# A decoder layer on one core: most of the attention moves between the rows of the expert stage, and the convolution becomes multiply-add chains

## The chip, the core and the metric

One core of a Trainium2 chip runs the whole program in one launch. TensorE (PE, matrix products and transposes, with its weight loads shown apart as PEld), VectorE (DVE), ScalarE (ACT), GpSimd (POOL) and SyncE (SP, which only issues transfers) run their own instruction streams and meet at semaphores; the DMA engines move data between DRAM and the on-chip memories SBUF and PSUM. The metric is device time in microseconds, lower is better.

## The reference

One step of a one-layer decoder for a prompt of 1024 tokens and 8 sample rows of one token each. All data are 32-bit floats, D_MODEL is 1024.

```
def mixer_inputs(h, w_in, q_gain, k_gain):
    z = h @ w_in
...
    q = rmsnorm(z[..., :o1].reshape(*lead, N_Q_HEADS, HEAD_DIM), q_gain)
    k = rmsnorm(z[..., o1:o2].reshape(*lead, N_KV_HEADS, HEAD_DIM), k_gain)
    v = z[..., o2:o3].reshape(*lead, N_KV_HEADS, HEAD_DIM)
    glu = z[..., o3:o4] * jax.nn.sigmoid(z[..., o4:])
...
        mixed = jnp.concatenate([att, cvo], axis=-1)
...
def finish(x, mixed, p, w_out, norm_ffn, peer_wq, peer_sub_keys, peer_u, peer_v, norm_ple, w_ple_proj, w_ple_gate):
    x = x + mixed @ w_out
    x = x + peer(rmsnorm(x, norm_ffn), peer_wq, peer_sub_keys, peer_u, peer_v)
    gate = jax.nn.sigmoid(rmsnorm(x, norm_ple) @ w_ple_gate)
    return x + (p @ w_ple_proj) * gate
```

Here `att` is attention of 8 query heads over 2 key heads in a window of 128 positions, and `cvo` a causal depthwise convolution of width 31 over 512 channels, followed by a layer norm and x·sigmoid(x). `peer` picks, for each token, 8 heads x 16 = 128 experts out of 16384 by two rounds of top-16, and adds up w·v over them, with w = g·gelu(u·h). Each expert is a row of 1024 numbers of u and 1024 of v, so every token reads 1 MiB of table rows of its own.

## The kernel before

The program has two blocks, one after the other. SBUF is one `arena`, cut up by name; its areas are used again in the second block.

**`mixer`.** The prompt is 8 tiles of 128 tokens (partitions are tokens), and a ninth tile holds the 8 sample rows. A loop runs over the tiles. Per tile: rms norm, 8 transposes (L730), the gain with the copy out of PSUM (L579), the projection with w_in (`product`, L743: 8 steps of k into banks of 512, 512, 512 and 256 columns of ZB), norms of q and k (L596 to L604), the gated product, attention (scores L766, scale and bias in one pass over 128x2048 L647, exponentials on ACT L482, 16 transposes of the probabilities, mix L814), the convolution, layer norm, the product with w_out (L784) and the residual (L628). The result x1 goes to DRAM, tile by tile. The convolution takes four channel groups per tile; for each, DVE multiplies a sliding window by the 31 taps into a 128x3968 buffer (L634) and sums it along the taps (L635). After the eighth tile come the sample rows, with the caches, and while they run the 7 MiB of the query weights `peer_wq` are loaded (L373) over the place of w_in.

**`experts`.** The tiles are taken again, 8 times 128 expert rows. Row k of a tile is the k-th chosen expert of each of its 128 tokens: POOL issues one indirect gather of 128 x 8 KB (L1099) into a slot of a ring of 8, DVE takes the dot product of the u half with h (L1366; h lies in the PSUM area HP, put there by L1150), ACT makes gelu and weight (L1155, L1158) and a diagonal matrix of the weights (L1165), and the v half is added up, by PE with that diagonal matrix into VA (L1565, four products of 512 columns a row, two passes each), or, for every fifth row and the last one, by DVE into XP, in PSUM as well (L1377). What used the row last frees its slot, and the gather eight rows on waits for it. The dot of row j stands ahead of the DVE addition of row j-2.

```
def by_vector(k):

    return k % 5 == 0 or k == CHOICES - 1
```

Work of other tiles is put between the rows by hand, by row number: the ranking of the next tile (queries, scores, top-16 lists and pairs) through `RANK_AT` and `DELAY`, and the end of the tile before (second norm, `gate_product` L1598, the stores). SP loads and stores in the order of its own list. For tile 0 the ranking stands ahead of the rows, and the rows of a head start as soon as it is ranked. w_ple and w_gate (5 MiB) are loaded as the first rows start.

Of the kernel before, what the change touches and what calls it, by code (L numbers as in the profile page):

```python
# [29 lines left out]
AHEAD = 42136  # L30
# [7 lines left out]
RING = 8  # L38
MAIN_ROWS = 7
# [9 lines left out]
X_AT = 44  # L49

# [40 lines left out]
def by_vector(k):  # L91

    return k % 5 == 0 or k == CHOICES - 1


def v_turn(k):

    return sum(by_vector(i) == by_vector(k) for i in range(k))


PE_ROWS = sum(not by_vector(k) for k in range(CHOICES))
DVE_ROWS = CHOICES - PE_ROWS

# [13 lines left out]
TURN, S_TURN = count_turns()  # L117

# [32 lines left out]
def over_partitions(vector, n):  # L151

    return vector.partition_broadcast(n)


def hymba_step(nc, x_prompt, x_sample, cache_k, cache_v, state_conv, p_prompt, p_sample, norm_mix, w_in,
               q_gain, k_gain, attn_sinks, conv_dw_w, conv_dw_b, conv_ln_g, conv_ln_b, w_out, norm_ffn,
               peer_wq, peer_sub_keys, peer_uv, norm_ple, w_ple_proj, w_ple_gate,
               y_prompt, y_sample, new_k_prompt, new_v_prompt, new_conv_prompt,
               new_k_sample, new_v_sample, new_conv_sample):  # L160
    with ExitStack() as ctx:
        def sb(name, shape, dt=F32):
            return ctx.enter_context(nc.sbuf_tensor(name, shape, dt))

        ident = sb("ident", [P, P])
        eps = sb("eps", [P, 1])
        norm_cols = sb("norm_cols", [P, 2, KD])
        arena = sb("arena", [P, ARENA])
        ahead = carve(arena, 0)
        wq_main = ahead(KD - 1, 2 * PH * P)  # L170
        main_end = ahead.at[0]
        ahead.at[0] = AHEAD

        ranking = dict(
            wq_main=wq_main,
            wq_last=ahead(2 * PH * P),
            hq=ahead(D),
            gain=ahead(D),
            key_rows=ahead(2, P),
            keysT=ahead(2, NKEY),  # L180
            hT=ahead(KD, P),
            small=ahead(16))
        for name in ("wq_in", "rank_rows_in", "xq_landed", "xq_rms", "hn_ready", "hnT_ready", "hT_copied", "keysT_ready",
                     "keysT_copied", "act_rank_step", "dve_rank_step"):
            ranking[name] = ctx.enter_context(nc.semaphore(name))

        x1 = nc.dram_tensor("x1", (NT + 1, P, D), F32, kind="Internal").ap()

        mixer(nc, ident, eps, norm_cols, arena, x1, x_prompt, x_sample, cache_k[0], cache_v[0], state_conv[0],
              norm_mix, w_in[0], q_gain, k_gain, attn_sinks, conv_dw_w[0], conv_dw_b, conv_ln_g, conv_ln_b,  # L190
              w_out[0], norm_ple, new_k_prompt, new_v_prompt, new_conv_prompt, new_k_sample, new_v_sample,
              new_conv_sample, ranking, norm_ffn, peer_wq[0], peer_sub_keys[0])
        experts(nc, ident, eps, norm_cols, arena, main_end, ahead.at[0], x1, p_prompt[0], p_sample[0],
                peer_uv[0], w_ple_proj[0], w_ple_gate[0], ranking, y_prompt, y_sample)


def mixer(nc, ident, eps, norm_cols, arena, x1, x_prompt, x_sample, cache_k, cache_v, state_conv, norm_mix, w_in,
          q_gain, k_gain, attn_sinks, conv_dw_w, conv_dw_b, conv_ln_g, conv_ln_b, w_out, norm_ple,
          new_k_prompt, new_v_prompt, new_conv_prompt, new_k_sample, new_v_sample, new_conv_sample, ranking,
          norm_ffn, peer_wq, sub_keys):  # L200
    wq_main, wq_last, wq_in = ranking["wq_main"], ranking["wq_last"], ranking["wq_in"]
    xq, small = ranking["hq"], ranking["small"]
    with ExitStack() as ctx:  # L203
# [3 lines left out]
        ZB = ctx.enter_context(nc.psum_tensor("ZB", [P, 4 * BANK], F32))  # L207
        TB = ctx.enter_context(nc.psum_tensor("TB", [P, 4 * BANK], F32))

        take = carve(arena, 0)  # L210
        win_w = take(KD, DIN)
        wout_w = take(KD, D)
        x_in = take(D)
        x_res = take(D)
        xn = take(D)
        hT = take(KD, P)
        squares = take(D)
        qk = take(QW + KW)
        vwin = take(2, KW)
        glu = take(CONV)  # L220
        gate = take(CONV)
        kwin = take(WIN)
        qT = take(GROUP, P)
        gluT = take(CT, HIST + P)
        bias = take(HEADS, WIN)
        bias_prev = take(HEADS, P)
        probs = take(HEADS, WIN)
        probsT = take(2 * HEADS, P)
        mixedT = take(KD, P)
        acc = take(CT, P)  # L230
        conv_y = take(CT, P)
        conv_s = take(CT, P)
        chan_rows = take(CONV)
        chan = take(CT, TAPS + 3)
        norm_rows = take(P)
        qg = take(HD)
        kg = take(HD)
        sinks = take(HEADS)
        sink_rows = take(1)
        stat = take(64)  # L240

        s_take = carve(arena, take.at[0])
        sbias = s_take(P + 4)
        new_rows = s_take(P)
        own = s_take(NB)
        new_T = s_take(P)
        take.at[0] = s_take.at[0]
        q_blocks = bias_prev.rearrange("p a b -> p (a b)")[:, 0:NB * 72]
        k_rows = probsT[:, 0:8, :]
        v_rows = probsT[:, 8:16, :]  # L250
        keysT = bias.rearrange("p a b -> p (a b)")[:, 0:NB * SKEYS].rearrange("p (b k) -> p b k", k=SKEYS)
        st_rows = probs.rearrange("p a b -> p (a b)")[:, 0:2 * CONV].rearrange("p (g c) -> p g c", g=2)
        hist = hT.rearrange("p a b -> p (a b)")[:, 0:CT * NB * TAPS].rearrange("p (c b j) -> p c b j", c=CT, b=NB)
        prod = squares[:, 0:CT * NB * TAPS].rearrange("p (c b j) -> p c b j", c=CT, b=NB)
        assert take.at[0] <= ARENA, take.at[0]
        s_qT = TB[:, 0:QW].rearrange("p (i t) -> p i t", t=P)

        ssq, rms, rstd = stat[:, 0:1], stat[:, 1:2], stat[:, 2:3]
        ss10, rms10, rstd10 = stat[:, 3:13], stat[:, 13:23], stat[:, 23:33]
        top, ntop, esink = stat[:, 33:41], stat[:, 41:49], stat[:, 49:57]  # L260
        more = take(64)
        den, rden = more[:, 0:8], more[:, 8:16]
        bn6, mv, rms_c, rstd_c, dsink = more[:, 16:22], more[:, 22:24], more[:, 24:25], more[:, 25:26], more[:, 26:34]
        assert take.at[0] <= AHEAD, take.at[0]
        products = arena[:, ARENA - P * TAPS:ARENA].rearrange("p (t j) -> p t j", j=TAPS)

# [12 lines left out]
        ln_ready, lnT_ready, cy_ready, mix_ready, o_ready, x1_ready = (sem(n) for n in ("ln_ready", "lnT_ready", "conv_affine_ready", "mixed_ready", "w_out_ready", "x1_ready"))
        tail_stored, samples_in, outs_stored, copied_over = sem("prompt_tail_stored"), sem("samples_in"), sem("outs_stored"), sem("caches_copied")  # L280
# [19 lines left out]
        def _(sp):  # L300
# [1419 lines left out]
```

## Time and profile before

| what | us |
|---|---|
| time, median of 3 runs | 3262.18 (3260.56 to 3264.61) |
| the profiled execution, its span | 3266.6 |
| DVE busy in it | 2543.8 (78%) |
| PE busy in it | 2643.6 (81%) |
| dot of the first expert row starts | 582.53 |
| moved by the DMA engines | 1140.53 MB, mean 349 GB/s |

The span is the profiled execution's own time from first to last instruction; it lies 4.4 us (0.13%) above the median. The busy shares are averages over two blocks that are limited by different things, so they are to be read by stretch. The rows are shown below.

### The profile page before, as it was taken

The numbers are of one execution on the slowest core, as the hardware profiler recorded it, in microseconds if no ns is written. First come the engines' busy times: TensorE is split into PE (matmuls) and PEld (weight loads), VectorE is DVE, ScalarE is ACT, GpSimd is POOL, SyncE is SP. The second block draws the span as 40 slices with busy tenths as digits, with TensorE's granted clock in tenths as the row PEclk, the third lists the DMA queues.
The fourth block names the chain that finished last, engine by engine and source line by source line (L and its number), as shares of the span: only waits on it lengthen the run. The fifth ranks groups of instructions, "written<-read, shape, count | busy, mean of one in ns | idle before, by whom it ended". The sixth has DMA issues, their size and how long they took to land.

```text
span 3266.6 us, 27633 instructions
## 1 busy us (share of the span) xinstructions
PE 2643.6 (81%) x8042; PEld 1294.4 (40%) x8042; DVE 2543.8 (78%) x4886; ACT 1262.1 (39%) x3582; POOL 1002.4 (31%) x1072
## 2 busy tenths in 40 slices
PE   6899898778887878787878887788788877878988
PEld 3555444434433433344334433443344333434422
DVE  4889984898876887688868886888688868886555
ACT  2332333344343434333443444344434443444333
POOL 1000000333333333333333333343333333333232
PEclk8999998899998999989999999999989988998889
DMA  6000004999999999999999999999999999999996
GB/s 208 20 32 26 26 29 150 419 409 420 420 420 420 418 416 415 420 408 416 415 420 412 412 416 419 415 408 419 419 412 416 412 420 414 414 411 416 365 382 259
DMA packets 168790, 1140.53 MB, mean 349 GB/s; under 512 B 21241, under 2 KB 24937, under 8 KB 35521
## 3 DMA queue, kind: packets, MB, share of 16 engines
q0 software_dynamic: 148608, 1082.20, 80.5%
q1 hardware_dynamic: 20040, 56.71, 4.9%
q8 instruction: 57, 0.93, 0.1%
q14 instruction: 85, 0.69, 0.1%
HBM read 1129.65 MB, written 10.69 MB: 349 GB/s over the span
## 4 chain that ended last, share of the span: by engine, by line
DMA 34%; PE 22%; DVE 17%; ACT 6%; issue 4%; POOL 0%; ACTq 0%; DVEq 0%; POOLq 0%
DMA arena<-in_peer_uv_dram,arena 34%; PE VA L1565 16%; DVE arena L1366 7%; DVE XP L1377 2%; DVE arena L1297 2%; PE QB L1598 2%; PE QB L1545 2%; DVE arena L1294 2%; ACT arena L1165 1%; ACT L1155 1%; DVE arena L1301 1%; ACT arena L1158 1%; PE QB L1662 1%; ACT L1144 1%; ACT arena L1155 1%
## 5 line engine op out<-in xcount | busy, mean ns | idle before, releaser
L1565 PE MATMUL VA<-arena 128*128 128x512 f32 x3232 | 1683.7, 661 | 526.7 <-ACT arena L1165 524.9
L1366 DVE CUSTOM_DVE_ANT_0 arena<-arena,HP 128x1024 f32<-128x1024 f32 x1024 | 1232.2, 1218 | 502.6 <-DMA arena<-in_peer_uv_dram,arena 493.5
L1099 POOL DMA_INDIRECT arena<-in_peer_uv_dram,arena x1032 | 981.0, 951 | 1691.9 <-PE VA L1565 931.1
L1565 PEld LDWEIGHTS VA<-arena 128*128 128x128 f32 x3232 | 624.0, 206 | 1426.0 <-ACT arena L1165 798.1
L1155 ACT ACTIVATE arena<-arena 128x1 f32<-128x1 f32 x1024 | 206.3, 201 | 1378.6 <-DVE arena L1366 1364.9
L1165 ACT ACTIVATE arena<-ident,arena 128x128 f32<-128x128 f32 x808 | 324.3, 401 | 76.8 <-ACT arena L1158 2.6
L1158 ACT ACTIVATE arena<-arena 128x1 f32<-128x1 f32 x1024 | 301.5, 294 | 33.3
L1545 PEld LDWEIGHTS QB<-arena 128*128 128x128 f32 x2048 | 254.3, 196 | 63.7 <-issue 63.7
L1377 DVE SCALAR_TENSOR_TENSOR XP<-arena,XP 128x1024 f32<-128x1024 f32 x200 | 256.8, 1284 | 16.7 <-ACT arena L1158 16.7
L1545 PE MATMUL QB<-arena 128*128 128x128 f32 x2048 | 253.6, 279 | 2.6 <-PEq L203 2.6
L743 PE MATMUL ZB<-arena 128*128 128x512 f32 (+3 forms) x576 | 225.2, 547 | 12.3 <-DVE arena L579 12.3
L743 PEld LDWEIGHTS ZB<-arena 128*128 128x128 f32 (+1 forms) x576 | 102.9, 181 | 125.2 <-issue 107.0
L427 POOL COPY arena<-arena 128x1024 f32<-128x1024 f32 x8 | 8.3, 1040 | 445.5 <-DVE arena L652 445.5
L784 PE MATMUL ZB<-arena 128*128 128x512 f32 (+1 forms) x288 | 141.1, 643 | 0.0
L635 DVE TENSOR_REDUCE arena<-arena 128x128 f32<-128x3968 f32 x32 | 137.1, 4286 | 1.1
L1598 PE MATMUL QB<-arena 128*128 128x512 f32 (+1 forms) x288 | 136.5, 603 | 1.3 <-DVE arena L1437 1.3
L634 DVE TENSOR_TENSOR arena<-arena 128x3968 f32<-128x3968 f32 x32 | 137.1, 4286 | 0.3
L1294 DVE MAX8 arena<-arena 128x8 f32<-128x128 f32 (+1 forms) x388 | 118.6, 332 | 14.8 <-ACT arena L1137 7.9
L1297 DVE FIND_INDEX8 arena<-arena 128x8 uint32<-128x128 f32 (+1 forms) x388 | 124.8, 329 | 0.0
L730 PE MATMUL TB<-ident,arena 128*128 128x128 f32 (+5 forms) x270 | 43.9, 310 | 56.6 <-DVE arena L618 24.8
L1366 DVE DVE_READ_ACCUMULATOR2_ANT arena<- 128x1 f32 x1024 | 84.2, 82 | 0.0
L784 PEld LDWEIGHTS ZB<-arena 128*128 128x128 f32 (+1 forms) x288 | 54.6, 197 | 71.4 <-issue 71.3
(213 smaller groups left out, 1611.5 us busy)
## 6 DMA issues: line engine op xcount, KB each, us to landing
arena<-in_peer_uv_dram,arena POOLq DMA_INDIRECT x1032, 13.1
arena<-x SPq DMA_DIRECT2D x17, 512.0 KB, 7.9
arena<-in_x_prompt_dram SPq DMA_DIRECT2D x16, 512.0 KB
arena<-in_peer_wq_dram SPq DMA_DIRECT2D x8, 1024.0 KB, 14.8
arena<-in_w_in_dram SPq DMA_DIRECT2D x8, 896.0 KB, 12.8
x<-arena SPq DMA_DIRECT2D x8, 512.0 KB
arena<-in_w_ple_gate_dram SPq DMA_DIRECT2D x1, 4096.0 KB, 27.3
out_dram<-arena SPq DMA_DIRECT2D x7, 512.0 KB
```

The costliest lines, as they stand in the source:

```text
L743: return nc.tensor.matmul(ZB[0:R, cols], hT[:, k, 0:R], win_w[:, k, cols], start=(k == 0), stop=(k == KD - 1))
L784: last = nc.tensor.matmul(ZB[0:R, (first_bank + c) * BANK:(first_bank + c + 1) * BANK], mixedT[:, k, 0:R], wout_w[:, k, c * BANK:(c + 1) * ...
L1099: nc.gpsimd.indirect_dma_start(rows[slot(turn)], None, peer_uv, bass.IndirectOffsetOnAxis(ap=index, axis=0)).then_inc(landed[slot(turn)], 16)
L1155: steps.link(nc.scalar.activation(dot, dot, ACT.Gelu))
L1158: nc.scalar.activation(dot, dot, ACT.Copy, scale=gates[:, t % 2, k:k + 1]).then_inc(weights_ready, 1)
L1165: nc.scalar.activation(diag[:, n % DIAGS, :], ident[:, :], ACT.Copy, scale=dot).then_inc(diag_ready, 1)
L1297: last = nc.vector.max_index(out_i[:, m, part8], out[:, m, part8], values[:, m, :])
L1366: nc.vector.tensor_tensor_reduce(out=u_row(turn), in0=u_row(turn), in1=HP[:, :], scale=1.0, scalar=0.0, op0=ALU.mult, op1=ALU.add, accum_o ...
L1377: nc.vector.scalar_tensor_tensor(out=xf if k == CHOICES - 1 else XP[:, :], in0=v_row(turn), scalar=weight, in1=XP[:, :], op0=ALU.mult, op1 ...
L1545: last = nc.tensor.matmul(QB[:, at:at + P], wq[k][:, m * P:(m + 1) * P], hT[:, k, :], start=(k == 0), stop=(k == KD - 1))
L1565: last = nc.tensor.matmul(VA[:, c:c + BANK], diag[:, n % DIAGS, :], v_row(turn)[:, c:c + BANK], start=v_turn(k) == 0, stop=v_turn(k) == PE ...
L1598: last = nc.tensor.matmul(QB[0:R, c:c + BANK], x2T[:, k, 0:R], w_gate[:, k, c:c + BANK], start=(k == 0), stop=(k == KD - 1))
```

## The change

The two blocks become one, in three stretches.

*The prologue* takes steps i = 0 to 8 (8 is the sample tile). Step i projects tile i, with the pieces of other tiles put between its four banks; only tiles 0 and 1 get their attention and w_out here (`EARLY` = 2). q, k, v and the convolution's output of the other tiles are stored to DRAM (`q_spill`, `k_spill`, `v_spill`, `c_spill`). The convolution works on pairs of tiles: for each of 4 channel groups and 31 taps one DVE instruction over 128x256 multiplies by the tap and adds, 124 to a pair, 62 of them in each step from step 2 on, and the last 62 behind the loop. Each waits for the one four before it, which wrote the same channel group. norm_mix is multiplied into w_in once.

*Between prologue and rows* stand the sample rows' attention and the ranking of the first head of tile 0.

*The expert rows.* Attention and w_out of tiles 2 to 7 take 37 rows each, from row 2 on, through tile 0 and tile 1, to row 224 (counted over both); then w_out of the sample rows, to row 234. SP loads a tile's q, k, v, convolution output and x, and stores its x1. PSUM areas QB, OB and AB are used by this work, so h of tiles 0 and 1 lies in SBUF (`h_rows`), and the sums of the DVE additions of tiles 0 to 2 too (`x_sums`). The ring has 6 slots through tiles 0 to 2, then 8. In tiles 0 and 1 DVE takes every fourth row, not every fifth (33 rows of 128, not 27). w_gate and w_ple are loaded once w_out is done, at about row 236; the end of tile 0 and of tile 1 moves into tile 2. Tiles 3 to 7 are as before.

```
+EARLY = 2
+PAIR = 2 * P
+TAP_OPS = CT * TAPS
+HALF_OPS = TAP_OPS // 2
+
+FIRST_RING, RING = 6, 8
+RING_TILES = 3
+HP_TILES = 2
+XP_TILES = 3
+
+BG_FIRST, BG_STEP = 2, 37
+WO_CONV_AT = (1, 3, 5, 7, 10, 12, 16, 18)
+WO_ATT_AT = (28, 28, 30, 30, 32, 32, 34, 34)
+BG_AT = dict(scores0=0, soft0=2, exp0=4, den0=6, norm0=7, turn0=9, turn_copy0=10, mix0=12, mix_copy0=13,
+             scores1=14, soft1=16, exp1=18, den1=20, norm1=21, turn1=23, turn_copy1=24, mix1=26, mix_copy1=27, residual=36)
...
-def by_vector(k):
...
-    return k % 5 == 0 or k == CHOICES - 1
...
+def by_vector(t, k):
+
+    return k % (4 if t < 2 else 5) == 0 or k == CHOICES - 1
...
+def slot(turn):
+
+    return turn % FIRST_RING if turn < FIRST_TURNS else (turn - FIRST_TURNS) % RING
...
-            def conv_chunk(c, steps):
-
-                line = gluT[:, c, 0:P]
-                windows = bass.AP(tensor=line.tensor, offset=line.offset, ap=[list(line.ap[0]), [1, P], [1, TAPS]])
-                steps.link(TT(products, windows, chan[:, c, 0:TAPS].unsqueeze(1).to_broadcast([P, P, TAPS]), ALU.mult))
-                steps.link(nc.vector.tensor_reduce(acc[:, c, :], products, AX.X, ALU.add))
...
+                for m in range(first, first + n):
+                    j, c = divmod(m, CT)
+                    if j == 0:
+                        nc.vector.tensor_scalar(out[:, c, :], line[:, c, 0:PAIR], chan[:, c, 0:1], chan[:, c, TAPS:TAPS + 1],
+                                                ALU.mult, ALU.add).then_inc(conv_step, 1)
+                    else:
+                        dve.wait_ge(conv_step, p * TAP_OPS + m - CT + 1)
+                        STT(out=out[:, c, :], in0=line[:, c, j:j + PAIR], scalar=chan[:, c, j:j + 1], in1=out[:, c, :],
+                            op0=ALU.mult, op1=ALU.add).then_inc(conv_step, 1)
...
+        def h_of(t):
+            return h_rows if t < HP_TILES else AB[:, :]
+
+        def sums_of(t):
+            return x_sums if t < XP_TILES else OB[:, :]
...
+            for i in range(1, NT + 1):
+                project(i, 0)
+                turn_glu(i - 1)
+                if i >= 5:
+                    conv_back(i - 5)
...
+                project(i, 1)
+                if i >= 4:
+                    conv_to_tokens(i - 4)
...
+                project(i, 2)
+                if i < SAMPLE:
+                    turn_x(i + 1)
...
+                project(i, 3)
+                turn_qk(i)
```

## Rows read from the trace of the kernel before

**Rows 1.** The page: DMA in 40 slices of the span, and one costly group.

```profile
DMA  6000004999999999999999999999999999999996
GB/s 208 20 32 26 26 29 150 419 409 420 420 420 420 418 416 415 420 408 416 415 420 412 412 416 419 415 408 419 419 412 416 412 420 414 414 411 416 365 382 259
...
L1565 PE MATMUL VA<-arena 128*128 128x512 f32 x3232 | 1683.7, 661 | 526.7 <-ACT arena L1165 524.9
```

**Rows 2.** Busy time by stretch: length, PE, PEld, DVE, ACT, POOL, PEclk, DMA, GB/s.

```profile
400.00:500.00 100.00, 93.94 (x333) 44.97 (x331) 90.06 (x53) 27.36 (x65) 3.61 (x4) 0.97 0.10 32
582.50:908.90 326.40, 260.18 (x851) 133.89 (x852) 292.21 (x731) 131.98 (x396) 119.19 (x125) 0.91 1.01 417
908.90:1236.65 327.75, 259.64 (x751) 123.75 (x750) 260.71 (x564) 133.15 (x395) 121.41 (x129) 0.92 1.01 417
```

**Rows 3.** Groups by line on DVE, 908.9 to 1236.65: busy, mean ns, idle before.

```profile
L1366 DVE CUSTOM_DVE_ANT_0 arena<-arena,HP 128x1024 f32<-128x1024 f32 x128 | 154.1, 1218 | 62.2 <-DMA arena<-in_peer_uv_dram,arena 61.1
L1377 DVE SCALAR_TENSOR_TENSOR XP<-arena,XP 128x1024 f32<-128x1024 f32 x26 | 33.4, 1284 | 0.0
```

**Rows 4.** Timeline, starts of four events: start, duration.

```profile
17.14 26.00 PE L743 MATMUL ZB<-arena 128*128 128x512 f32 x64 [1.32 <-DVE arena L579]
...
499.36 0.69 ACT L446 ACTIVATE arena<-ZB 8x640 f32<-8x640 f32 x1 [2.47 <-PE ZB L743]
...
571.50 1.14 POOL L1099 DMA_INDIRECT arena<-in_peer_uv_dram,arena  x1 [16.27 <-DVE arena L1348]
...
582.53 1.22 DVE L1366 CUSTOM_DVE_ANT_0 arena<-arena,HP 128x1024 f32<-128x1024 f32 x1
```

**Rows 5.** Groups by line and shape, 0 to 575: busy, mean ns, idle before.

```profile
L743 PE MATMUL ZB<-arena 128*128 128x512 f32 x384 | 172.3, 603 | 12.3 <-DVE arena L579 12.3
L635 DVE TENSOR_REDUCE arena<-arena 128x128 f32<-128x3968 f32 x32 | 137.1, 4286 | 1.1
L634 DVE TENSOR_TENSOR arena<-arena 128x3968 f32<-128x3968 f32 x32 | 137.1, 4286 | 0.3
L784 PE MATMUL ZB<-arena 128*128 128x512 f32 x256 | 125.0, 640 | 0.0
L730 PE MATMUL TB<-ident,arena 128*128 128x128 f32 x242 | 39.3, 310 | 44.3 <-DVE arena L618 22.3 <-DVE arena L602 12.6 <-DVE arena L663 8.9
L743 PE MATMUL ZB<-arena 128*128 128x256 f32 x128 | 30.8, 385 | 0.0
L814 PE MATMUL TB<-arena 128*64 128x128 f32 x256 | 26.6, 276 | 0.0
L766 PE MATMUL TB<-arena 64*128 64x256 f32 x128 | 26.4, 422 | 0.0
L647 DVE SCALAR_TENSOR_TENSOR arena<-TB,arena 128x2048 f32<-128x2048 f32 x8 | 18.3, 2291 | 2.9 <-DVE arena L635 2.9
L628 DVE TENSOR_TENSOR arena<-ZB,arena 128x1024 f32<-128x1024 f32 x8 | 9.8, 1221 | 15.7 <-PE ZB L784 15.7
```

**Rows 6.** Timeline on DVE: two operations in a row.

```profile
47.04 0.28 DVE L602 TENSOR_TENSOR arena<-arena 128x128 f32<-128x128 f32 x1
47.24 0.68 DVE L604 TENSOR_TENSOR arena<-ZB,arena 128x512 f32<-128x512 f32 x1
```

**Rows 7.** Timeline: gathers beside DVE operations with two SBUF inputs.

```profile
579.16 0.94 POOL L1099 DMA_INDIRECT arena<-in_peer_uv_dram,arena  x1 [0.30 <-issue]
579.25 0.42 DVE L1343 TENSOR_TENSOR arena<-arena 128x256 f32<-128x256 f32 x1
...
988.94 1.22 DVE L1445 TENSOR_TENSOR arena<-arena 128x1024 f32<-128x1024 f32 x1
989.24 1.73 POOL L1099 DMA_INDIRECT arena<-in_peer_uv_dram,arena  x1 [0.78 <-PE VA L1565]
```

**Rows 8.** The gather's own line: count, minimum, median, maximum, first and last start.

```profile
L1099 POOL DMA_INDIRECT arena<-in_peer_uv_dram,arena x1032: 932/936/1954, 571.5 to 3227.2; - x172
...
DMA to landing us min/median/max: 5.4/13.1/23.5
```

More of the change, by code:

```diff
@@ L117, with count_slots @@
 TURN, S_TURN = count_turns()
+FIRST_TURNS = RING_TILES * CHOICES
+def slot(turn):
+    return turn % FIRST_RING if turn < FIRST_TURNS else (turn - FIRST_TURNS) % RING
+def count_slots():
+    before, last, landings, seen = {}, {}, {}, {}
+    for turn in range(NT * CHOICES + NB):
+        s = slot(turn)
+        before[turn], last[s] = last.get(s), turn
+        seen[s] = seen.get(s, 0) + 1
+        landings[turn] = seen[s]
+    return before, landings
+BEFORE, LANDINGS = count_slots()
 class Chain:
@@ L197, in mixer, with rows_of @@
[L197 to L202, printed above, removed]
+def rows_of(t):
+    return NB if t == SAMPLE else P
@@ L913, in experts @@
+        wq_main = take(KD - 1, 2 * PH * P)
+        wq_last = take(2 * PH * P)
+        w_gate = take(KD, D)
+        hq, gain = take(D), take(D)
+        key_rows, keysT = take(2, P), take(2, NKEY)
+        hT = take(KD, P)
+        small = take(16)
+        smalls_at = take.at[0]
         q_sb = take(MOST_LISTS, P)
@@ new lines, in _ @@
+            last.then_inc(sample_act, 1)
+            conv_affine(5)
+            take_queries(0, 0)
+            take_scores(0, 0)
+            conv_root(6)
+            rows64 = HEADS * NB
+            act.wait_ge(*sm_ready)
+            steps.link(nc.scalar.activation(s_probs, s_probs, ACT.Exp, bias=sntop[0:rows64, :], accum_out=sden[0:rows64, :]))
+            nc.scalar.activation(sesink[0:rows64, :], sdsink[0:rows64, :], ACT.Exp).then_inc(sample_act, 1)
+            conv_affine(6)
+            exponentials(0, 0)
@@ new lines, in att_den, with residual @@
+            def att_den(b, kv):
+                dve.wait_ge(e_ready, 2 * b + kv + 1)
+                steps.link(TT(aden, aden, aesink, ALU.add))
+                nc.vector.reciprocal(arden, aden).then_inc(r_ready, 1)
+            def residual(b):
+                R = rows_of(b)
+                out = AB if b < EARLY else OB
+                dve.wait_ge(o_ready, b + 1)
+                dve.wait_ge(res_in, (b + 1) * 16)
+                TT(x_res[0:R, :], out[0:R, :], x_res[0:R, :], ALU.add).then_inc(x1_ready, 1)
@@ new lines, in _ @@
+            last.then_inc(sample_pe, 1)
+            conv_back(5)
+            pe.wait_ge(wq_in, KD * 16)
+            pe.wait_ge(qk_ready, SAMPLE + 1)
+            pe.wait_ge(v_ready, SAMPLE + 1)
+            for a in range(2):
+                query(0, 0, a)
+            key_scores(0, 0)
+            pe.wait_ge(*hist_ready)
+            for b in range(NB):
+                last = nc.tensor.matmul(VA[0:rows64, 0:SKEYS], q_blocks[:, b * rows64:(b + 1) * rows64], s_keysT[:, b, :],
+                                        start=(b == 0), stop=(b == NB - 1))
@@ new lines, in _ @@
+            last.then_inc(sample_pe, 1)
+            conv_to_tokens(6)
+            conv_back(6)
+            pe.wait_ge(*sp_ready)
+            transpose(VA[:, BANK:BANK + rows64], s_probs[:, 0:P], rows64)
+            transpose(VA[:, BANK + P:BANK + P + rows64], new_rows[0:rows64, :], rows64).then_inc(sample_pe, 1)
+            conv_to_tokens(7)
+            for a in range(2):
+                query(0, 1, a)
+            pe.wait_ge(*spT_copied)
+            out = VA[:, 0:rows64]
+            nc.tensor.matmul(out, v_out[0:NB, :], new_T[0:NB, 0:rows64], start=True, stop=False)
```

2252 lines of the change are left out of this document (1356 added, 896 removed).

## The prediction

> **What bounds the kernel now.** I read the slices of the page first. The DMA line splits the run in two: nearly nothing for the first six slices, then 9s to the end at some 415 GB/s [rows 1]. So an average over the run says nothing, and the stretches have to be read apart. In the first one (400 to 500 us) PE is busy 94 of 100 us, DVE 90, DMA 10% [rows 2]: two engines that both have nearly no gap, so time is won there only by taking work off both. In the expert rows DMA is at its full share in tile 0 and in tile 1 (each stretch of the second and third row runs from the first row of one tile to that of the next), with 417 GB/s, while PE has 66 and 68 us to spare and DVE 34 and 67 [rows 2]. The groups by line say the same from the other side: of the 67 us that DVE idles in tile 1, 61 are ended by a gather's landing [rows 3]. A tile thus costs what its 128 MiB of table rows cost, 134.2 MB / 417 GB/s = 322 us of 327.75. The timeline gives the joint: the last projection is taken at 499.4, the first gather goes out at 571.5, the first dot starts at 582.5 [rows 4]. All in all: 582.5 us ahead of the rows, eight tiles, a tail that the change leaves alone. The change takes work out of the first term and puts it under the first tiles, where DMA sets the pace and is full.
>
> **The prologue, DVE.** Removed are 32 + 32 passes over 128x3968, 274 us [rows 5]. Added are 4 pairs x 124 = 496 multiply-adds over 128x256, a shape the trace does not show. Two sizes of one plain operation, 3968 columns in 4286 ns and 1024 in 1221 [rows 5], give 1.041 ns per column; the multiply-add of 1024 columns takes 1284 [rows 3], so 256 columns take 1284 - 768 x 1.041 = 484 ns. Where one operation does not need the one before, the next starts 0.08 us ahead of its end (47.04 + 0.28 against 47.24) [rows 6], and here each needs only the fourth before it. So start to start I take 0.40 us, 198 us in all; the other end is the full 0.484, 240 us. The Trainium skill speaks for that end: "VectorE: DVE Perf Modes", section "The DRAIN you can't avoid", has the next operation wait until the pipe is empty; by it the sum would be 240 and the first dot some 20 us later; the trace's overlap speaks against it, and I go by the trace.
>
> **The prologue, steps.** On DVE a step costs 62 x 0.40 = 24.8 plus norms, gated product and layer norm, estimated as six passes like 0.68 and four like 0.28 [rows 6], 5.2: 30. On PE it costs the projection, (172.3 + 30.8)/8 = 25.4, some 25 transposes at 39.3/242 = 0.16, 4.1, and the wait for the scaled tile, 12.3/8 = 1.5 [rows 5]: 31. A tile's attention and w_out on PE are (26.6 + 26.4)/8 + 16 x 0.16 + 125/8 = 24.8 [rows 5], on DVE 8.8 (four passes of 256 columns, a maximum over 1024 and small ones for each key head, 3.8 twice, and the residual, 1.22). Two tiles of it lie in steps 2 to 8. Step 0's projection ends as before, at 17.1 + 26 = 43 [rows 4]; the next one, 31 more, and the sigmoid and copies, estimated at 12, put the first complete pair at 86. Steps 2 to 7 are six of 31 on PE with some 35 of attention, 221; on DVE 197; the two trade places from step to step, and I take 230 (35 to 42 a step). Step 8 then starts at 316, its projection ends at 351, DVE's last 62 multiply-adds and norms at 382. The 7 MiB of query weights, 17.6 us at 417 GB/s [rows 2], load from 351 on and hide under that; without that cover they would cost up to 18. Sample attention, its convolution and the ranking of the first head are what is late next: an estimated 25 us on DVE and ACT (the same road with the sample's w_out takes 72 now, 499.4 to 571.5 [rows 4]). First gather at 407.5, first dot 11 later [rows 4], about 419. Gain 582.5 - 419 = 163; bounds 405 and 445, 177 and 137.
>
> **Tile 0.** 126 rows carry 3.4 of the six moved tiles. Each brings q, k, v, convolution, x and the store of x1, 1.835 MB, so 6.2 MB, 15 us at 417 GB/s: DMA 326.4 + 15 = 341. DVE had 292.2 [rows 2]; six more of its additions at 1.284 [rows 3] and 3.4 x 8.8 give 330, in bursts of 3.8 us. PE had 260.2 [rows 2], gives up six rows of four products at 0.661 [rows 1] = 16 at most, gets 3.4 x 24.8 = 84: 328, at a granted clock of 0.91. Three engines at 96% or more of 341, joined by a ring of six slots, do not hide each other wholly. All hidden is 341; all of DVE's 38 us on top is 326.4 + 15 + 38 = 379. I take the middle, 360: +34.
>
> **Tiles 1 and 2.** Tile 1: 2.6 moved tiles and the 5.2 MB of w_gate and w_ple, 10 MB, 24 us: DMA 352; DVE 260.7 + 8 + 23 = 292 has room [rows 2], so I add only 8 for the coupling: 360, +32 (bounds 352 and 382). Tile 2 gets tile 0's late end, some 25 us of PE and its loads, where both have room: +10 (3 to 20). From tile 3 on nothing. SP's list waits for each store in order, but its loads are a tile ahead, 37 rows or 95 us, so I cost it at nothing; if a load is late, the row loop stops for it, which is in the 379.
>
> **The sum.** 3266.6 - 163 + 34 + 32 + 10 = 3180 against the profiled span; that execution lies 4.4 above the median, so 3176.
>
> **h and the sums in SBUF.** A pass over 128x1024 with both inputs in SBUF takes 1.22 [rows 7], as the dot with PSUM does (1.218 [rows 3]): nothing by itself. But a gather that began inside such a pass took 1.73 instead of 0.94, and a pass that began inside a gather took its usual 0.42 [rows 7]. So POOL pays, up to 0.8 us; its row is then 0.94 + 0.30 + 0.79 = 2.03, under the 2.56 that a row has: latency, not pace. The Trainium skill, "SBUF — State Buffer", section "Who interferes with whom", lets such a pass and GpSimd's reads exclude each other, whoever comes first, so that the dots would wait too; the longer gather agrees, the pass at 579.25 does not. That dots wait for a gather in progress is a rival of its own: a gather fills 0.94 of a row's 2.56 us [rows 7], a dot that meets one waits half of it, 0.17 us on the mean, 44 us over the 256 dots of two tiles if none of it is hidden: 3220.
>
> **The rivals.**
> *Engines take turns in the prologue.* If multiply-adds take 0.484 each, or PE's pieces and DVE's wait for one another at 42 to 47 us a step, the first dot comes at 440 to 470, so 3200 to 3230, with tiles near their upper bounds 3250. For it: the tight coupling now, 94 and 90% [rows 2]; against it: the order is looser, since DVE always has multiply-adds to do.
> *Dots wait for gathers:* 3220, as worked out above.
> *All is hidden down to DMA:* tiles 341, 352, 331, first dot at 405: 3266.6 - 177 + 42 - 4.4 = 3127. For it: DMA is at its full share now with the other engines at 80 to 90%.
> *Slower: the short ring sets the pace.* A DVE addition comes two rows behind its dot, so of six slots four rows remain for the round: landing, dot 1.22, addition 1.28, gather and its issue 1.24, about 0.4 of signals, L + 4.2 in all, so (L + 4.2)/4 per row. At the shortest landing, 5.4 us [rows 8], this is 2.4 us, just under 2.56. The whole gain is gone when three tiles grow by 163/3 = 54 us each, to 2.98 us a row, at L = 7.7. The median landing is 13.1 [rows 8], but with eight deep queueing is in it. At 3.1 us a row it is 3262 + 44 = 3306. For it: rows of this size beside bursts of other loads; against it: fewer gathers in flight land faster each.
>
> **How the numbers follow.** Forecast 0.53, own range 3140 to 3215; turns in the prologue 0.14; waiting dots 0.06; all hidden 0.10; slower 0.13; gains and losses equal within 0.2% (6.5 us, what a measurement of this kernel tells from no change) 0.04. So faster 0.83, same 0.04, slower 0.13. The range leaves out the last two and little else: 3115 to 3250.
>
> **What would show it.** Right: first dot near 419; multiply-adds 0.40 apart; steps of 35 to 42 us; tiles of about 360, 360, 338 and then 328; DVE busy near 330 in tile 0, its waits there still ended by landings. Wrong: multiply-adds 0.48 apart or a first dot past 445; a DMA share well under 1 in tiles 0 to 2 with gathers released by additions (the ring); dots longer than 1.22 (the port); tiles past 380.

## The result, and the profile after

The changed kernel took 3229.27 us (median of 4 runs, 3223.72 to 3231.49) against 3263.39 (3260.56 to 3269.48) for the kernel before beside it: ratio 0.9891, 95% interval 0.9877 to 0.9905, 34 us won. The forecast was 3176, 86 us won. The time lies inside the range and the sign is right, but less than half of the forecast gain came. The profiled execution has a span of 3228.7.

The page, the slices that answer to [rows 1], and the group of the multiply-adds:

```profile
DMA  7101379999999999999999999999999999999996
GB/s 238 41 31 55 121 291 352 372 365 365 401 378 369 391 405 396 406 400 394 419 419 419 418 419 419 414 414 412 419 415 413 408 420 420 411 414 415 382 380 265
...
L1348 DVE SCALAR_TENSOR_TENSOR arena<-arena 128x256 f32<-128x256 f32 x480 | 192.8, 478 | 0.0
```

The gathers of table rows start in the sixth slice, not in the eighth; but for the next 13 slices the 9s of the DMA line stand over 352 to 406 GB/s, where slices 8 to 20 had 408 to 420 before [rows 1]. The time that was won ahead of the rows is partly given back there. The starts (first gather, copy of h, first dot; the first and last stand for the kernel before in [rows 4]):

```profile
404.70 1.14 POOL L847 DMA_INDIRECT arena<-in_peer_uv_dram,arena  x1 [117.87 <-PE VA L2055]
...
421.58 1.06 ACT L1076 ACTIVATE arena<-arena 128x1024 f32<-128x1024 f32 x1
...
425.55 1.22 DVE L1592 CUSTOM_DVE_ANT_0 arena<-arena 128x1024 f32<-128x1024 f32 x1
```

The first dot starts 157.0 us sooner than before (582.5). Busy time by stretch, each stretch from the first dot of a tile to that of the next, tiles 0 to 2 and, on its own cut, tile 3 (columns as in [rows 2]):

```profile
425.50:812.40 386.90, 328.90 (x1191) 179.48 (x1189) 329.22 (x812) 187.65 (x512) 148.10 (x127) 0.94 0.93 356
812.40:1192.20 379.80, 307.67 (x944) 149.44 (x944) 286.16 (x620) 160.24 (x463) 150.53 (x130) 0.91 0.98 387
1192.20:1535.30 343.10, 279.89 (x808) 133.21 (x808) 264.11 (x569) 142.91 (x406) 122.26 (x128) 0.93 1.00 400
...
1532.00:1860.00 328.00, 257.64 (x748) 123.95 (x748) 261.63 (x564) 133.23 (x395) 123.96 (x130) 0.92 1.01 419
```

From first dot to first dot the same tiles took 329.5, 327.9, 328.4 and 328.2 us before. So the account is: 157.0 won ahead of the rows; 57.4 lost in tile 0, 51.9 in tile 1, 14.7 in tile 2; 5 won behind it; net 38 between the two profiled executions. Tiles 0 and 1 are the question. In tile 0 neither DVE (329 of 387) nor PE (329) nor DMA (0.93) is full, and in tile 1 DVE is 43 us less busy than in tile 0 and the tile takes nearly as long. The waits of DVE, four rows of tile 0 and then one of tile 1 (us in total, times, longest):

```profile
DVE arena L1592 <- DMA arena<-in_peer_uv_dram,arena: 36.8, 31, 3.2
DVE arena L1386 <- PE AB L1883: 4.0, 1, 4.0
DVE arena L1605 <- ACT arena L1127: 3.7, 2, 3.1
DVE arena L1602 <- ACT arena L1127: 3.2, 1, 3.2
...
DVE arena L1592 <- DMA arena<-in_peer_uv_dram,arena: 86.7, 64, 4.7
```

DVE still waits for landings, though DMA moves less than it could. The gathers of tile 0, on POOL and then in the DMA view (median us from issue to landing):

```profile
L847 POOL DMA_INDIRECT arena<-in_peer_uv_dram,arena x127 | 148.3, 1167 | 239.9 <-PE VA L2100 121.8 <-DVE arena L1605 93.4 <-issue 15.9
...
arena<-in_peer_uv_dram,arena POOLq DMA_INDIRECT x127, 8.6
```

and tile 0 before, the same two views:

```profile
L1099 POOL DMA_INDIRECT arena<-in_peer_uv_dram,arena x127 | 121.6, 958 | 209.0 <-PE VA L1565 103.6 <-DVE XP L1377 81.8 <-issue 13.1
...
arena<-in_peer_uv_dram,arena POOLq DMA_INDIRECT x127, 12.0
```

A gather lands sooner after its issue than before (8.6 us against 12.0), so it does not come late for a slower transfer: it is issued late. 215 of the 240 us that POOL idles ahead of its gathers are ended by an addition, which frees a slot. They were 185 of 209 before, with eight slots, so this row alone does not price the ring; the experiments do.

### The profile page after: what moved, and what is told of

Its sections match the earlier page's. It is cut to its first block, busy times and chain, and to the rows that moved or that the text cites. A ratio compares the mean times of both kernels' runs of the same rounds, so it can differ in the third digit from the quotient of the medians.

```text
span 3228.7 us, 28068 instructions
## 1 busy us (share of the span) xinstructions
PE 2606.7 (81%) x7994; PEld 1282.1 (40%) x7994; DVE 2452.0 (76%) x5377; ACT 1343.0 (42%) x3702; POOL 1067.4 (33%) x1067
## 4 chain that ended last, share of the span: by engine, by line
DMA 34%; PE 29%; DVE 21%; ACT 8%; issue 6%; POOL 2%; SPq 1%; ACTq 0%; DVEq 0%; POOLq 0%
DMA arena<-in_peer_uv_dram,arena 33%; PE VA L2100 16%; DVE arena L1592 6%; DVE arena L1348 3%; PE QB L2002 3%; PE QB L2155 2%; DVE arena L1463 2%; DVE arena L1605 2%; DVE arena L1460 2%; PE VA L1790 2%; ACT arena L1134 1%; ACT L1124 1%; POOL arena L847 1%; DVE OB L1605 1%; DVE arena L1467 1%
## 5 line engine op out<-in xcount | busy, mean ns | idle before, releaser
L847 POOL DMA_INDIRECT arena<-in_peer_uv_dram,arena x1032 | 1040.5, 1008 | 1866.4 <-PE VA L2100 943.7
L1592 DVE CUSTOM_DVE_ANT_0 arena<-arena,AB 128x1024 f32<-128x1024 f32 x768 | 926.1, 1219 | 426.1 <-DMA arena<-in_peer_uv_dram,arena 418.9
L1592 DVE CUSTOM_DVE_ANT_0 arena<-arena 128x1024 f32<-128x1024 f32 x256 | 309.7, 1223 | 125.0 <-DMA arena<-in_peer_uv_dram,arena 123.5
L1348 DVE SCALAR_TENSOR_TENSOR arena<-arena 128x256 f32<-128x256 f32 x480 | 192.8, 478 | 0.0
L1605 DVE SCALAR_TENSOR_TENSOR OB<-arena,OB 128x1024 f32<-128x1024 f32 x125 | 160.5, 1284 | 11.8 <-ACT arena L1127 11.8
L1790 PE MATMUL VA<-arena 128*128 128x512 f32 (+1 forms) x288 | 133.6, 615 | 0.0
L1605 DVE SCALAR_TENSOR_TENSOR arena<-arena 128x1024 f32<-128x1024 f32 x90 | 115.4, 1282 | 4.4 <-ACT arena L1127 4.3
L1790 PE MATMUL QB<-arena 128*128 128x512 f32 (+3 forms) x288 | 99.9, 498 | 1.1 <-ACT arena L882 1.1
L1907 PE MATMUL OB<-arena 128*128 128x512 f32 x192 | 95.8, 601 | 0.4 <-DMA arena<-c_spill 0.4
L1772 PE MATMUL OB<-ident,arena 128*128 128x128 f32 (+2 forms) x243 | 38.5, 297 | 60.8 <-DVE arena L1363 24.6
```

Of the source, the lines that this page charges most:

```text
L847: nc.gpsimd.indirect_dma_start(rows[slot(turn)], None, peer_uv, bass.IndirectOffsetOnAxis(ap=index, axis=0)).then_inc(landed[slot(turn)], 16)
L1348: STT(out=out[:, c, :], in0=line[:, c, j:j + PAIR], scalar=chan[:, c, j:j + 1], in1=out[:, c, :], op0=ALU.mult, op1=ALU.add).then_inc(conv ...
L1592: nc.vector.tensor_tensor_reduce(out=u_row(turn), in0=u_row(turn), in1=h_of(t), scale=1.0, scalar=0.0, op0=ALU.mult, op1=ALU.add, accum_ou ...
L1605: STT(out=xf if k == CHOICES - 1 else total, in0=v_row(turn), scalar=weight, in1=total, op0=ALU.mult, op1=ALU.add).then_inc(vd_used, 1)
L1790: return nc.tensor.matmul(ZC(c, R, n), x_hT[t % 2][:, k, 0:R], win_w[:, k, cols:cols + n], start=(k == 0), stop=(k == KD - 1))
```

## The experiments

Lengths are in us, tiles from first dot to first dot, all from the profile of the run; the changed kernel has 386.9, 379.8, 343.1 and then 327.8 (mean of tiles 3 to 6). Times of a single run each, save the last two (median of 4); the tiles are always those of one execution.

| run | time | first dot | tile 0 | tile 1 | tile 2 |
|---|---|---|---|---|---|
| slots6_all | 3326.5 | 428.0 | 389.6 | 378.6 | 343.4 |
| slots5_first | 3356.3 | 427.0 | 423.0 | 422.1 | 387.9 |
| no_background | 3200.5 | 436.8 | 358.3 | 362.7 | 346.7 |
| loads_cut | 3222.9 | 427.5 | 386.1 | 377.0 | 341.6 |
| fifth_row | 3241.4 | 426.6 | 389.4 | 383.6 | 350.1 |
| no_background_fifth | 3202.3 | 435.4 | 360.8 | 369.4 | 343.4 |
| add_sooner | 3230.2 | 426.1 | 389.5 | 374.9 | 343.3 |
| soft_split | 3255.3 | 428.4 | 397.8 | 380.9 | 346.0 |
| no_background_h_psum | 3189.0 | 431.9 | 355.7 | 356.0 | 350.0 |
| slots6_h_sbuf | 3373.8 | 425.7 | 388.2 | 380.1 | 353.9 |
| dve_cut | 3219.0 | 428.2 | 379.0 | 377.7 | 344.3 |
| act_cut | 3231.0 | 431.9 | 384.8 | 379.2 | 342.7 |
| pe_cut | 3242.0 | 428.7 | 383.6 | 377.8 | 350.2 |
| engines_cut | 3203.1 | 428.0 | 363.5 | 374.7 | 341.9 |
| transfers_cut | 3228.7 | 432.9 | 385.1 | 371.3 | 345.9 |
| h_psum | 3239.2 | 425.6 | 385.5 | 389.7 | 349.3 |
| h_psum_slots7 | 3217.8 | 427.9 | 376.2 | 371.7 | 350.8 |

How far a tile scatters from run to run can be read from the table. Tiles 0 to 2 of `slots6_all` run the changed kernel's own code and differ from it by 2.7, 1.2 and 0.3 us. The code of tile 2 is left as it is by `loads_cut` and by `pe_cut`, and it took 341.6 and 350.2. So a difference below some 8 us in one tile of one run is not clear of the scatter.

The theory was RING: six slots, not the bytes, set the pace of tiles 0 to 2. Its rivals were LOAD (the moved work fills the engines) and DMA (its transfers slow the gathers).

**The number of slots.** Six for all tiles, then five in the first three:

```
-    return turn % FIRST_RING if turn < FIRST_TURNS else (turn - FIRST_TURNS) % RING
+    return turn % FIRST_RING
```

> The ring of six slots is kept through all tiles, nothing else changes. Theory RING (a slot is held about 15.5 us per row in tile 2, 2.68 us a row for six of them, so six slots are short even without moved work): the quiet tiles 3 to 6 grow from 328 to about 342 us each, the run ends near 3290. Theories LOAD (the moved work fills the engines) and DMA (the moved work's transfers slow the gathers): tiles 3 to 6 stay at 328, the run at 3229.

```
-    return turn % FIRST_RING if turn < FIRST_TURNS else (turn - FIRST_TURNS) % RING
+    return turn % (FIRST_RING - 1) if turn < FIRST_TURNS else (turn - FIRST_TURNS) % RING
```

> Tiles 0 to 2 run on five slots in place of six, nothing else changes. Theory RING: the pace of tiles 0 to 2 follows the number of slots, a slot held 16 to 17 us over five is 3.2 to 3.4 us a row, tiles 0 and 1 become 410 to 435 us, tile 2 about 380, the run 3320 to 3380. Theory LOAD: the engines' work is the same, tiles 0 and 1 stay within 10 us, the run near 3240. Theory DMA: the same as LOAD, since the bytes are the same.

By stretch, tiles 3 to 6 on six slots:

```profile
1539.60:1887.70 348.10, 260.16 (x750) 124.27 (x750) 261.33 (x565) 133.38 (x394) 121.85 (x129) 0.93 0.99 393
1887.70:2227.70 340.00, 259.67 (x750) 123.20 (x750) 261.46 (x565) 133.15 (x394) 120.98 (x128) 0.92 0.99 399
2227.70:2572.80 345.10, 263.95 (x750) 127.31 (x750) 261.70 (x564) 133.12 (x394) 121.22 (x128) 0.91 0.99 395
2572.80:2920.20 347.40, 263.17 (x750) 124.93 (x750) 261.30 (x565) 133.16 (x394) 120.88 (x128) 0.91 0.99 392
```

Nothing but the ring differs: the engines' busy times are those of tile 3 above, and the mean tile is 345.2 (342 expected), 17.4 more than 327.8. The run's own time missed the 3290 by 36 us, since tile 7 and the end behind it grew too, by 17 and 5 us. That is 2.70 us a row, with a median landing of 8.7 us (the DMA view of the second of these stretches, copied below), where eight slots have 13.1 [rows 8].

```profile
arena<-in_peer_uv_dram,arena POOLq DMA_INDIRECT x128, 8.7
```

And with five slots, tiles 0 to 2:

```profile
427.00:850.00 423.00, 342.21 (x1196) 182.44 (x1194) 331.06 (x812) 189.18 (x512) 147.44 (x127) 0.92 0.86 323
850.00:1272.10 422.10, 323.64 (x944) 153.25 (x944) 286.50 (x620) 161.89 (x463) 151.73 (x129) 0.88 0.91 349
1272.10:1660.00 387.90, 298.00 (x808) 140.63 (x808) 266.29 (x568) 143.56 (x406) 122.38 (x128) 0.88 0.93 352
```

36, 42 and 45 us more, with the same work, as RING had it. RING stands; LOAD and DMA alone do not.

**Without the moved work.** In `no_background` the stages are never issued, and SP copies x to x1 ahead of the rows; in `loads_cut` the loads fetch one partition:

```
-        if BG_FIRST + (b - EARLY) * BG_STEP + BG_AT[stage] == t * CHOICES + j:
+        if False:
...
-    for b in range(EARLY, NT):
+    for b in range(NT, NT):
...
+            for b in range(EARLY, NT):
+                sp.dma_start(x1[b], x_prompt[0, b * P:(b + 1) * P, :]).then_inc(x1_copied, 16)
```

> Attention, w_out and residual of prompt tiles 2 to 7 are left out with their loads and stores (x1 of these tiles is a copy of x made in the prologue); six slots, h and sums in SBUF, every fourth row to DVE stay. Theory RING: six slots alone cost about 12 us a tile, so tiles 0 and 1 come to 340 to 345, the run near 3150. Theory LOAD or DMA: with the work gone tiles 0 and 1 go back to 328 or a little less in tile 0, the run near 3125.

```
-                sp.dma_start(aqT, q_spill[b]).then_inc(aq_in, 16)
+                R = P if b <= EARLY else 1
+                sp.dma_start(aqT[0:R], q_spill[b][0:R]).then_inc(aq_in, 16)
```

> For tiles 3 to 7 the loads of q, k, v, the convolution and x fetch one partition in place of 128, so the engines do all the work on old data; the stores of x1 stay. Theory DMA: most of the 57 and 53 us of tiles 0 and 1 is the price of these transfers and goes, tiles 345 to 355, the run 3170 to 3190. Theory LOAD and theory RING: at most the bytes go, 1.3 MB a moved tile, 3 us each; tiles 0 and 1 shrink by 5 to 10 us each, the run 3210 to 3225.

The moved work costs 386.9 - 358.3 = 28.6 us in tile 0 and 379.8 - 362.7 = 17.1 in tile 1, about half as much as is lost there. Its loads give back 0.8 and 2.8 when they are cut, no more than the scatter: theory DMA, which had most of the loss in them, falls. But without the moved work tiles 0 and 1 are still 13 and 17 us longer than the 345.2 of quiet tiles on six slots. That is more than RING had for them (340 to 345), and the run's 3200.5 is 50 us past its 3150.

**DVE's rows and passes.** Four runs that each take something off DVE or shorten a slot's stay:

```
-    return k % (4 if t < 2 else 5) == 0 or k == CHOICES - 1
+    return k % 5 == 0 or k == CHOICES - 1
```

> In tiles 0 and 1 DVE adds every fifth row as in the others, not every fourth; the moved work stays. Quiet tiles with six slots took 2.70 us a row, tiles 0 and 1 without moved work 2.80 and 2.83, with it 3.02 and 2.97. Theory QUARTER (a row that DVE adds holds its slot some 2.4 us longer than one that PE adds, so more of them make a short ring shorter): tiles 0 and 1 shrink by 10 to 17 us each, the run 3195 to 3210. Theory PORT (h and the sums in SBUF slow dots or gathers): nothing is won there, PE gets 12.5 us more a tile, the run 3229 to 3245. Theory LOAD (PE is the engine that is full): 3240 or more.

> The kernel without the moved work (attention, w_out and residual of prompt tiles 2 to 7 left out), with every fifth row to DVE in tiles 0 and 1. Theory QUARTER: tiles 0 and 1 come to the 2.70 us a row of quiet tiles with six slots, 345 us, the run near 3170 (3200 with every fourth). Theory PORT: they stay at 2.80 to 2.83, the run at 3195 to 3205.

```
-                    if j >= 2 and by_vector(t, j - 2):
-                        add_row(t, j - 2)
+                    if j and by_vector(t, j - 1):
+                        add_row(t, j - 1)
```

> DVE adds row j-1 behind the dot of row j, not row j-2, in all tiles; all work stays. Theory RING: the slot of a DVE row is free one row, some 2.5 us, sooner, on a quarter of the rows 0.6 us of a mean 17.7, so 3% of the pace while six slots set it: tiles 0 to 2 shrink by 8 to 12 us each, the others, which DMA sets, by nothing; the run 3195 to 3210. Theory LOAD: no change, or longer by waits of DVE for weights that are not ready: 3229 to 3250.

```
-BG_AT = dict(scores0=0, soft0=2, exp0=4,
+BG_AT = dict(scores0=0, softa0=1, softb0=2, softc0=3, exp0=4,
```

> The scale-and-bias passes and the maximum of the moved attention, 3.8 us in one row, are spread over three rows (two passes, two passes, the maximum); all work stays. Theory BURST (the moved work costs 28 and 17 us in tiles 0 and 1 because it comes in bursts that six slots cannot bridge): a third to a half of it goes, the run 3207 to 3220. Theory LOAD (the sum of the work counts, not its grain): 3225 to 3232.

QUARTER falls in both runs: with every fifth row tiles 0 and 1 are 2 to 7 us longer, with the moved work and without, where 10 to 17 us less were expected. `add_sooner` is a miss for RING as I had put it: DVE's rows are added a row sooner, and tiles 0 to 2 shrink by 2 us in all, where 24 to 36 were expected. What DVE waits less for landings in tile 0 it waits more for weights:

```profile
DVE arena L1592 <- DMA arena<-in_peer_uv_dram,arena: 27.6, 22, 3.1
DVE arena L1605 <- ACT arena L1127: 11.9, 8, 4.3
DVE arena L1602 <- ACT arena L1127: 4.8, 1, 4.8
DVE arena L1386 <- PE AB L1883: 4.5, 2, 4.3
```

Against the changed kernel's rows above, 9 us less for landings (36.8 to 27.6) are 10 us more for weights (6.9 to 16.7). `soft_split` does not answer its question: the first passes stand one row sooner now, when the scores that they read are not done yet, and DVE waits for PE there, 12.5 us in place of 4.0. So BURST was not tested:

```profile
DVE arena L1389 <- PE AB L1892: 12.5, 5, 6.0
```

**h in SBUF.** First h of tiles 0 and 1 in PSUM, without the moved work (`HP_TILES = 0`), then h in SBUF in all tiles, on six slots (`HP_TILES = NT`):

> The kernel without the moved work, with h of tiles 0 and 1 in PSUM in place of SBUF (every fourth row to DVE, sums in SBUF, six slots stay). It took 3200.5 us with h in SBUF, 2.80 and 2.83 us a row. Theory PORT (with h in SBUF a dot has two SBUF inputs and a gather that meets it takes longer): tiles 0 and 1 come to the 2.70 us of quiet tiles with six slots, 345 us, the run to 3165 to 3178. Theory QUARTER or any other: 3195 to 3205.

> Six slots through all tiles, as in the run that took 3326.5 us, and h in SBUF through all tiles. Theory PORT: the quiet tiles 3 to 6 grow from 345 to 356 to 362 us each, the run to 3380 to 3410. Without PORT: 3320 to 3333.

PORT is right in kind and was sized too high. The gathers of tile 0 without the moved work, h in SBUF and then h in PSUM (groups by line on POOL: busy, mean):

```profile
L838 POOL DMA_INDIRECT arena<-in_peer_uv_dram,arena x127 | 150.7, 1186 | 208.8 <-DVE arena L1596 105.9 <-PE VA L2091 72.7 <-issue 21.1
```

```profile
L838 POOL DMA_INDIRECT arena<-in_peer_uv_dram,arena x127 | 120.4, 948 | 236.4 <-DVE arena L1597 114.6 <-PE VA L2092 95.1 <-issue 17.3
```

A gather takes 0.24 us more on the mean, while the dots of the same two stretches take 1.222 and 1.218. The tiles give 2.6 and 6.7 us for it without the moved work, which is within the scatter; in quiet tiles on six slots h in SBUF costs 10.5, 8.8, 15.1, 4.5 and 4.4 us (tiles 2 to 6), 8.7 on the mean, all five the same way, where 11 to 17 were expected. The Trainium skill, "SBUF — State Buffer", section "Who interferes with whom", names this pair, and has whoever comes second wait; the longer gather agrees, a longer dot is not in these rows.

**Which engine.** The moved work's instructions on one engine are cut to 8 columns, then on all three, then its transfers alone (part of PE's cut is shown):

```
-                for i in range(GROUP):
+                for i in range(GROUP if b < EARLY else 1):
+                    C = WIN if b < EARLY else 8
```

> The moved work's DVE passes are cut to 8 columns (scale and bias, maximum, residual), its PE, ACT and transfers stay. The moved work as a whole costs tile 0 28 us (3.02 against 2.80 a row) and tile 1 17 us (2.97 against 2.83). Theory DVE (DVE, 327 of 387 us busy in tile 0, loses dots to the 3.8 us passes): most of the 45 us goes, the run 3185 to 3200. If PE or ACT carries it: 3215 to 3230.

> The moved work's ACT passes are cut to 8 columns and its exponentials are copies, so that no table is loaded for them either; PE, DVE and transfers stay. Theory ACT (a row's gelu and weight wait behind 5.5 us of exponentials and two table loads, and the row holds its slot meanwhile): most of the 45 us goes, the run 3185 to 3200. If PE or DVE carries it: 3215 to 3230.

> The moved work's PE products and transposes are cut to 8 columns or to one; DVE, ACT and transfers stay. Theory PE (a row's addition waits behind 25 us of products a tile, and the row holds its slot meanwhile; PE is 329 of 387 us busy in tile 0): most of the 45 us goes, the run 3185 to 3200. If DVE or ACT carries it: 3215 to 3230.

> All three cuts at once: the moved work's passes on DVE, ACT and PE are 8 columns wide, its transfers and the order of its waits stay whole. Each cut alone gave 8, 2 and 3 us in tile 0 and about 2 in tile 1, of 28 and 17. Theory TOGETHER (the engines wait for each other, so cutting one moves the wait to the next): tiles 0 and 1 come to 2.80 to 2.85 us a row, the run 3185 to 3200. Theory TRANSFERS (the stores of x1 and loads carry it): tiles 0 and 1 stay at 2.90 to 2.95, the run 3210 to 3220.

> All transfers of the moved work, stores of x1 among them, are cut to one partition (x1 of tiles 2 to 7 is a copy of x made ahead of the rows); the engines do all of the moved work. Cutting the loads alone gave 1 and 3 us in tiles 0 and 1. Theory TRANSFERS: tiles 0 and 1 come to 2.80 to 2.88 us a row, 12 us or more each. Theory TOGETHER: 2.93 to 3.02, at most 5 us each. The first dot comes some 5 to 10 us later for the copies.

Alone the cuts of DVE, ACT and PE give 7.9, 2.1 and 3.3 us in tile 0, 13 in sum and each within the scatter (PE's own products ran slower in `pe_cut`, see the last section); together they give 23.4 of the 28.6. By stretch, tiles 0 and 1 with the three cut:

```profile
428.00:791.50 363.50, 272.76 (x1000) 151.00 (x998) 310.45 (x792) 139.02 (x428) 148.27 (x127) 0.92 0.96 379
791.50:1166.20 374.70, 278.50 (x815) 134.86 (x815) 272.05 (x605) 125.67 (x403) 152.01 (x129) 0.87 0.99 392
```

and with the transfers cut:

```profile
432.90:818.00 385.10, 327.10 (x1194) 178.75 (x1192) 329.05 (x813) 188.30 (x512) 149.81 (x127) 0.95 0.90 348
818.00:1189.30 371.30, 306.38 (x944) 149.50 (x944) 285.32 (x621) 160.09 (x463) 152.10 (x129) 0.91 0.97 381
```

So in tile 0 it is the engines together. That the next engine holds the row once the work is taken off one is the reading that fits; no run followed it. In tile 1 the engines give 5.1 of 17.1 and the transfers, stores of x1 among them, 8.5, both about as large as the scatter. TOGETHER is right in tile 0; how tile 1 divides stays open.

**A version with seven slots.** w_out of the moved tiles accumulates in AB, in 8 of their 37 rows, so that OB holds h of tiles 0 and 1; then the room of h and of the residual makes a seventh slot for these two tiles (shown are edits of the first of the two runs):

```
-WO_CONV_AT = (1, 3, 5, 7, 10, 12, 16, 18)
-WO_ATT_AT = (28, 28, 30, 30, 32, 32, 34, 34)
+WO_CONV_AT = (28, 28, 29, 29, 30, 30, 31, 31)
+WO_ATT_AT = (32, 32, 33, 33, 34, 34, 35, 35)
...
-            return h_rows if t < HP_TILES else AB[:, :]
+            return OB[:, :] if t < HP_TILES else AB[:, :]
```

> All work stays; w_out of the moved tiles is put into AB, in rows 28 to 35 of each 37, so that OB holds h of tiles 0 and 1 in PSUM. Theory PORT: 0.10 us a row less over 256 rows, the run near 3203, unless the tighter w_out costs some of it. Without PORT: 3225 to 3240.

> As the run with h in PSUM and w_out in AB, and the room of h and of the residual's buffer makes a seventh slot in tiles 0 and 1 (six in tile 2, eight after). Theory RING: from five to six slots tiles 0 and 1 fell by 36 and 42 us, in quiet tiles from six to eight by 17; a seventh takes 15 to 25 us from each, the run to 3155 to 3175. Theory LOAD (the engines' work sets the pace once the ring is at six): 3195 to 3205, as without it.

Of 4 runs each beside the kernel before (3261.78), `h_psum` took 3239.18 (ratio 0.9914, 0.9883 to 0.9945) and `h_psum_slots7` 3217.82 (0.9860, 0.9832 to 0.9888). The first wins nothing: tile 1 is 10 us longer, and whether that comes of w_out being packed into fewer rows was not tried apart. The seventh slot, with the residual's move and SP's changed order that it needs, takes, one run against the other, 9.3 us from tile 0 and 18.0 from tile 1, 21 from the run, and its interval lies below the changed kernel's ratio, 0.9891, though the two intervals just overlap. It is less than the 30 to 50 that RING had for it. Tiles 0 and 1 with seven slots:

```profile
427.90:804.10 376.20, 322.52 (x1179) 177.92 (x1178) 326.50 (x811) 186.41 (x512) 126.10 (x128) 0.93 0.95 371
804.10:1175.80 371.70, 305.63 (x958) 149.60 (x958) 283.66 (x621) 159.15 (x463) 128.22 (x127) 0.92 0.98 390
```

## Why the prediction was right and wrong

**The prologue: right.** The multiply-add was priced at 0.484 us and 0.40 from start to start; it takes 0.478, and 480 of them fill 192.8 us, 0.402 each. The overlap held, and with it the sum that went by the trace's row and not by an empty pipe. The parts around it missed both ways and cancelled in part, which is luck: step 2 starts at 94.3 (86 forecast), steps 2 to 7 take 28.0 to 38.6 us, 207 in all (35 to 42, and 230), the ninth projection ends at 340.6 (351), the last multiply-add at 377.7 (382). Engines taking turns, the rival with a first dot past 440, falls. The first gather goes out at 404.7 (407.5 forecast). The first dot comes at 425.5, not 419: ACT places h only at 421.6, behind the convolution's last affine passes, and DVE has the ranking of the next head in front of the dot. The term was 157 of 163.

**Tile 0, +34 forecast, +57.4 measured; tile 1, +32 and +51.9: here the prediction failed.** The steps that failed are "I take the middle" for tile 0, a sum of transfers at 15 us and half of DVE's 38, with the ring only as a name for the coupling, and "so I add only 8 for the coupling" for tile 1. Measured, the parts are others. Six slots: 17.4 us in a quiet tile, priced at nothing in the sum. The moved work: 28.6 us in tile 0, of which the engines together make 23.4, near the 19 of the forecast, and the transfers 1.8 where 15 stood. h in SBUF: 2.6 and 6.7 us, priced at nothing, and within the scatter. If the quiet tiles' price of six slots holds here, this leaves 57.4 - 28.6 - 2.6 - 17.4 = 8.8 in tile 0 and 51.9 - 17.1 - 6.7 - 17.4 = 10.7 in tile 1. The load of w_gate and w_ple, 12.5 us by its bytes, lies in tile 1, and tile 0 carries its own ranking, but no run took these apart, so that remainder stays open. The sums of the DVE additions, in SBUF in all these runs, show no price: tile 2 has them there too and took 343.1, no more than the quiet tiles' 345.2 with the sums in PSUM.

Tile 0 passed the 379 that was to be its worst case, and a tile past 380 was one of the prediction's own signs of being wrong. Another, a DMA share well under 1 in tiles 0 to 2 with gathers released by additions, came for tile 0 (0.93) and hardly for the others (0.98, 1.00). A small part is the reading of the kernel before: the stretch of 326.4 us for tile 0 ends at 908.9, while the first dot of tile 1 starts at 912.03, so from first dot to first dot 360 was +31.

**The rival of the short ring had the mechanism and the wrong shape.** It asked at which pace the ring takes over from DMA, found (L + 4.2)/4 = 2.4 us at the shortest landing, under 2.56, and so left it out below that point. There is no such point: quiet tiles on six slots run at 2.70 us a row while DMA still moves 395 GB/s. Nor is the formula right: with L = 8.7 it gives 3.2. And a slot's stay is no sum of fixed parts: in `add_sooner` DVE's rows are added a row sooner, and tiles 0 to 2 were 2 us shorter in all where such a sum had 24 to 36. That six slots keep too little in hand to bridge the spread of landings and the engines' bursts is the reading that fits the 17.4 and the 28.6 us; the run that was to test it, `soft_split`, did not.

**Tile 2: +10 forecast, +14.7 measured.** The late end of tile 0 was priced at 3 to 20; tiles 3 to 6 on six slots without any late end lose 17.4, so the ring suffices for it, and that 10 came near is luck.

**The port: right in kind.** That gathers grow and dots do not was read correctly from two rows [rows 7]. "Latency, not pace" was wrong: on a short ring latency is pace, some 9 us a quiet tile. The rival of waiting dots had 3220, close to the measured 3229, by luck: the changed kernel's dots take 1.223 us with h in SBUF and 1.219 with h in PSUM, 1 us over 256 dots where 44 stood.

**All hidden down to DMA** would have needed 341 and 352; with seven slots the tiles stand at 376 and 372. What eight would give under the moved work was not tried, since SBUF has no room for them.

## What to carry to other kernels

A buffer taken from a ring of gathers is a term of its own in the sum, even where the shortest round trip would fit: price it by running the quiet part of the kernel on the shorter ring. Slack on each engine is not cover by itself: no engine was full in tile 0, and the moved work still cost 28.6 us there. Cutting one engine's share alone can return little where cutting all of them returns most (2 to 8 us against 23 here). Whether DMA is the bound is to be read from its GB/s beside its share.

## What was not expected of the hardware

On six slots the DMA line shows 0.99 of its engines' time at 392 to 399 GB/s, on eight 1.01 at 419: a share near 1 hides a loss of 5%.

Where work was taken off PE, its clock was lower. In `pe_cut`, tile 0, PE is busy 281 of 384 us in place of 329 of 387, the mean granted clock is 0.88 in place of 0.94, and the rows' own products take 0.706 us in place of 0.651, so 380 of them take back 21 of the 48 us. In tile 0 of three other runs with less work on PE it is 0.92 (`engines_cut`), 0.93 (`no_background`) and 0.89 (`no_background_h_psum`), with products of 0.681, 0.672 and 0.697 us. The last two give PE the same work, so the work taken off does not set the size of the drop alone; what does stays open. Stretch and group by line of `pe_cut`:

```profile
428.70:812.30 383.60, 280.70 (x999) 154.34 (x997) 328.64 (x812) 188.13 (x512) 150.68 (x127) 0.88 0.92 360
```

```profile
L2104 PE MATMUL VA<-arena 128*128 128x512 f32 x380 | 216.7, 706 | 101.1 <-ACT arena L1134 100.8
```

and the same group of the changed kernel:

```profile
L2100 PE MATMUL VA<-arena 128*128 128x512 f32 x376 | 194.9, 651 | 56.5 <-ACT arena L1134 56.2
```
